# Weight splits in quarters, loads sorted by release, and attention filler spaced by TensorE columns

**Profiler page.** How to read it: one execution, slowest core, us unless ns; L and a number is a source line. 1 busy time by engine, 2 the same in 40 slices (tenths; PEclk the granted TensorE clock), 3 DMA queues, 4 the chain that set the end, 5 groups by cost and what they waited for, 6 DMA issues and landing times.

```text
span 2686.8 us, 33332 instructions
## 1 busy us (share of the span) xinstructions
PE 2378.2 (89%) x13977; PEld 1890.7 (70%) x13977; DVE 1607.8 (60%) x1792; ACT 1250.9 (47%) x1284; POOL 344.6 (13%) x197
## 2 busy tenths in 40 slices
PE   5888889989959999999938788899899699999997
PEld 4767778889946666666617677888899466666664
DVE  3433423324559999999725335233345699999995
ACT  3233223322237777777613323233231477777774
POOL 0000000000021222222110000000000222222221
PEclk9989998989969999999959889889899699999999
DMA  5322222121379999999632311111233799999993
GB/s 212 128 95 86 84 93 106 38 84 62 140 291 374 385 389 386 389 387 387 234 115 99 127 71 44 42 44 44 78 113 141 293 373 387 389 390 390 389 386 130
DMA packets 67542, 563.89 MB, mean 210 GB/s; under 512 B 13392, under 2 KB 15296, under 8 KB 30784
## 3 DMA queue, kind: packets, MB, share of 16 engines
q1 hardware_dynamic: 51488, 512.05, 49.1%
q0 software_dynamic: 14464, 44.46, 5.7%
q10 hardware_dynamic: 1440, 5.24, 0.5%
HBM read 540.09 MB, written 21.63 MB: 209 GB/s over the span
## 4 chain that ended last, share of the span: by engine, by line
PE 78%; DVE 8%; DMA 6%; ACT 3%; issue 3%; SPq 1%; POOL 0%; DVEq 0%; ACTq 0%; POOLq 0%
PE ps L1168 39%; PE ps L935 13%; PE ps L924 7%; PE ps L953 4%; PE ps L969 3%; DMA MW<-in_w_mod 3%; PE ps L1091 3%; PE ps L894 2%; DMA WR<-in_w_in_out 2%; PE ps L1141 1%; PE ps L867 1%; DVE WL L1467 1%; ACT WH L1180 1%; SPq L682 1%; PE ps L1068 1%
## 5 line engine op out<-in xcount | busy, mean ns | idle before, releaser
L1744 DVE TENSOR_TENSOR w_lo<-ER,w_hi 128x2048 fp32r<-128x2048 f32 x378 | 857.2, 2288 | 112.1 <-ACT w_hi L1180 111.5
L1180 ACT ACTIVATE w_hi<-ER 128x2048 fp32r<-128x2048 f32 x384 | 736.0, 1918 | 204.0 <-PE ps L1168 197.7
L1168 PE MATMUL ps<-w_hi,xT 128*80 128x512 f32 x2048 | 568.8, 395 | 2.1 <-DVE xT L1752 2.1
L1168 PEld LDWEIGHTS ps<-w_hi,xT 128*80 128x80 f32 x2048 | 301.9, 149 | 164.6 <-DVE xT L1752 2.6
L1168 PE MATMUL ps<-w_lo,xT 128*80 128x512 f32 x1024 | 319.1, 393 | 0.0
L1168 PE MATMUL ps<-w_hi,hT 128*80 128x512 f32 x1024 | 290.8, 397 | 2.3 <-DVE hT L1752 2.3
L935 PE MATMUL ps<-HTH,WH 128*128 128x320 f32 x768 | 254.5, 331 | 2.9 <-ACT GS L1343 2.9
L935 PE MATMUL ps<-HTH,WL 128*128 128x320 f32 x768 | 249.3, 325 | 0.0
L935 PE MATMUL ps<-HTL,WH 128*128 128x320 f32 x768 | 248.6, 324 | 0.0
L1168 PEld LDWEIGHTS ps<-w_lo,xT 128*80 128x80 f32 x1024 | 152.2, 149 | 85.4 <-issue 1.6
L1168 PEld LDWEIGHTS ps<-w_hi,hT 128*80 128x80 f32 x1024 | 150.6, 150 | 82.2 <-DVE hT L1752 2.7
(11 more groups left out here) (258 smaller groups left out, 3716.9 us busy)
## 6 DMA issues: line engine op xcount, KB each, us to landing
ER<-in_w_gate SPq DMA_DIRECT2D x64, 2048.0 KB, 11.7
ER<-in_w_up SPq DMA_DIRECT2D x64, 2048.0 KB, 11.5
ER<-in_w_down SPq DMA_DIRECT2D x64, 2048.0 KB, 9.9
WR<-in_w_in_out SPq DMA_DIRECT2D x46, 1024.0 KB, 4.9
MW<-in_w_mod SPq DMA_DIRECT2D x40, 1024.0 KB, 4.9
MWE<-in_w_mod SPq DMA_DIRECT2D x8, 1024.0 KB, 9.3
x_norm<-XM POOLq DMA_DIRECT2D x10, 512.0 KB, 3.0
M<-g_rows POOLq DMA_DIRECT2D x8, 512.0 KB, 8.4
```

Of the source, the lines that this page charges most:

```text
L1168: last = nc.tensor.matmul(ps[0:CT, bank + h], lhs[:, a, 2 * q + k], w[:, n % UB, k, 512 * h:512 * h + 512], start=q == 0 and k == 0 and i ...
L1180: copy = lambda out, src, **kw: nc.scalar.activation(out, src, ACT.Copy, **kw)
L1744: TT(w_lo[:, n % UB], raw_of(n)[2], w_hi[:, n % UB].bitcast(f32), ALU.subtract).then_inc(lo_ready, 1)
```

**Starting point.**

| what | value |
|---|---|
| median of three runs | 2693.68 us |
| profiled execution, its own time | 2688.64 us |
| span of that execution | 2686.8 us |
| PE, DVE, ACT, POOL busy | 2378.2, 1607.8, 1250.9, 344.6 us |
| mean granted TensorE clock | 0.93 |

**Reference program.**

```python
def trunk_layer(x, cond, P, l, ctx):
    mod = (silu(cond) @ w_mod + b_mod)                 # "mp", "ms"
    sh1, sc1, g1, sh2, sc2, g2 = split(mod, 6)
    h = rmsnorm(x, norm1_g) * (1 + sc1) + sh1          # "x", "sq", "ht"
    aq, ak, av, bu, bv, cq, ck, cv, gl = split(h @ w_in)   # "q" (7 units of 256 columns), "g" (12 units)
    ...                                                # normed heads, axial rotation: "ns", "nr", "na", "tab"
    ob = chunk_gmlp(bu, bv, ...)                       # "gelu", "bn", "sv", "ob"
    oa = windowed_attention(...); oc = block_attention(...)   # "qt", "s", "mt", "st", "pv", "nm", "nt"
    merged = sum(sigmoid(gl_i) * (o_i @ w_o_i))        # "g", "p"
    x = x + g1 * (merged @ w_out)                      # "o" (4 units)
    h2 = rmsnorm(x, norm2_g) * (1 + sc2) + sh2
    return x + g2 * expert_choice_moe(h2, ...)
```

**Modification.** A split is now four steps `("w", unit, i)` of two of the eight row blocks each, spread over the steps t = 1 to 4 of the unit before (in the gates over chunks 1 to 3), and TensorE waits for each quarter by itself. The loads of a layer are sorted by the matmul group that frees their place. The gain vector b_v_norm gets its own semaphore. At the head of layer 1 three modulation steps stand where eight stood, and the first two modulation loads go ahead of the wait for the experts' sums. "tab" moves from before the first "ht" to behind the first projection unit. In the attention the filler is spread by a weight per step.

```diff
+LOAD = {"st": 10, "pv": 9, "s": 6, "qt": 4, "mt": 4, "nt": 4, "nm": 0}
+
+def weave_by_load(main, fill):
+    total = sum(LOAD[m[0]] for m in main)
+    out, k, at = [], 0, 0
+    for m in main:
+        out.append(m)
+        at += LOAD[m[0]]
+        while k < len(fill) and (k + 1) * total <= at * len(fill) + total // 2:
+            out += fill[k]
+            k += 1
+    return out + [t for f in fill[k:] for t in f]
...
+    def part(wu, *parts):
+        return [("w", wu, i) for i in parts] if wu < WU else []
...
     if l:
-        s += [("w", 0), ("w", 1)]
+        s += part(0, 0, 1, 2, 3) + part(1, 0, 1, 2, 3)
...
-        s += [("ms", l, MC - 1), ("w", 0), ("w", 1)]
+        s += [("ms", l, MC - 1)] + part(0, 0, 1, 2, 3)
     else:
-        for i in range(8):
+        for i in range(3):
             s += mod()
         s += [("sq", 0), ("sq", 1)]
-    s += [("tab",), ("ht", 0)]
+    s.append(("ht", 0))
...
         s.append(("q", 0, t))
+        if l == 0 and t:
+            s += part(1, t - 1)
+    s.append(("tab",))
     for t in range(NT):
         s.append(("q", 1, t))
-        if t == 0:
-            s.append(("w", 2))
         s.append(("ns", 1, t))
         if t in (1, 3):
             s += mod()
+        if t:
+            s += part(2, t - 1)
...
                 # gates: parts 0 and 2 behind "p" of chunks 1 and 2, parts 1 and 3 ahead of "p" of 2 and 3
-                k = [("g", v, i // 2, i % 2)] + mod() + [("p", v, i // 2, i % 2)]
-                if i == 0:
-                    if QU + v + 1 < WU:
-                        k.append(("w", QU + v + 1))
-                    if v + 1 < GV:
-                        k.append(("wo", v + 1))
+                k = [("g", v, i // 2, i % 2)] + mod()
+                if i >= 2:
+                    k += part(QU + v + 1, 2 * i - 3)
+                k.append(("p", v, i // 2, i % 2))
+                if i in (1, 2):
+                    k += part(QU + v + 1, 2 * i - 2)
+                if i == 2 and v + 1 < GV:
+                    k.append(("wo", v + 1))
...
-    s += weave(c, f)
+    s += weave_by_load(c, f)
...
-    s += weave(a, f)
+    s += weave_by_load(a, f)
...
             s.append(("o", w, t))
-            if t == 0:
-                s.append(("w", QU + GV + w + 1))
-            if w == 0 and t == 2:
-                s.append(("w", WU - 1))
+            if t:
+                s += part(QU + GV + w + 1, t - 1)
+            if w == 0 and t:
+                s += part(WU - 1, t - 1)
...
-LOADS = [[k for k in ALL if k[0] == l and k[1] in ("mp", "w", "wo")] for l in range(DEPTH)]
+def released(k):
+    l, kind = k[:2]
+    first = FG[0, "mp", 0, MC - 1 - EARLY] if l == 0 else -1
+    if kind == "w":
+        b = w_before(l, k[2])
+        return first if b is None or l and k[2] < 2 else b
+    if kind == "mp":
+        if early(k):
+            return FG[0, "mp", 0, k[3] - EARLY] if k[3] >= EARLY else -1
+        return FG[MSLOT[MSN[k] - 1]] if MSN[k] else first
+    if kind == "wo":
+        return FG[l, "p", k[2] - 2, 1, 1] if k[2] >= 2 else FG[l, "mp", l, MC + 1] if l else first
+    return FG[l, "q", 0, NT - 1]
+
+LOADS = [sorted([k for k in ALL if k[0] == l and (k[1] in ("mp", "wo") or w_part(k))] + [(l, "vgain")], key=released)
+         for l in range(DEPTH)]
...
-                ahead = 2 if l else 0
+                ahead = 4 if l else 0
                 for k in LOADS[l][:ahead]:
                     load(k)
                 if l:
                     sp.wait_ge(added, ADDED[l])
...
                         for k in range(KB):
+                            if t == 0 and k % 2 == 0:
+                                pe.wait_ge(w_low, WN[l, "w", u, k // 2] + 1)
...
-                        copy(WH[s][:, :, :], WR[s][:, :, :]).then_inc(w_high, 1)
+                        c = slice(2 * i, 2 * i + 2)
+                        copy(WH[s][:, c], WR[s][:, c]).then_inc(w_high, 1)
```

More of the change, by code:

```diff
@@ L159, in steps @@
             s.append(("q", u, t))
-            if t == 0:
-                s.append(("w", u + 1))
             if t < 4:
                 s += mod()
+            if t:
+                s += part(u + 1, t - 1)
             if u == 2:
@@ L172, in steps @@
         s.append(("q", 4, t))
-        if t == 0:
-            s.append(("w", 5))
         if t == 1:
@@ L178, in steps @@
             s += mod()
+        if t:
+            s += part(5, t - 1)
         if t >= 2:
@@ L186, in steps @@
             k = [("q", u, t)]
[L187 to L190, removed]
             if t < 4:
                 k += mod()
+            if t:
+                k += part(u + 1, t - 1)
+            if t == 2 and u == 6:
+                k.append(("wo", 0))
             if sv:
@@ L332, with w_part @@
 E_SLOT_N = [len(range(s, E * FFC, ERING)) for s in range(ERING)]
+def w_part(k):
+    return k[1] == "w" and k[3] == 0
+def released(k):
[13 more added lines that the diff above has]
+         for l in range(DEPTH)]
 def build(nc, A, outs, scratch):
@@ L516, in build @@
         par_in = sem("par_in")
-        PARS = 11
+        vg_in = sem("vg_in")
+        PARS = 10
         const_ready = sem("const_ready")
@@ L616, in w_free @@
                 eng.wait_ge(fg_done, b + 1)
-        def W_NO(l, wu):
-            return WN[l, "w", wu]
         def raw_of(n):
@@ L670, in load @@
                                      ).then_inc(w_in[w_slot(l, wu)], 16)
+                    elif k[1] == "vgain":
+                        sp.wait_ge(hq_done, l * 4 * NT + 2 * NT)
+                        sp.dma_start(VGAIN[:, :], A["b_v_norm"][l:l + 1].to_broadcast([128, 256])).then_inc(vg_in, 16)
                     else:
@@ L688, in _ @@
                     sp.wait_ge(added, ADDED[l])
[L689 to L692, removed]
                 if l == 0:
@@ L696, in _ @@
                     ahead = EARLY
+                    for d in range(DEPTH):
+                        sp.dma_start(bcol[:, d], A["b_col"][d]).then_inc(col_in, 16)
+                        sp.dma_start(ncol[:, d], A["n_col"][d]).then_inc(col_in, 16)
                 par(ROPE[:, :, :, :], A["rope"])
@@ L708, in _ @@
                     load(k)
-                    if k[1] == "w" and k[2] == 2:
-                        sp.wait_ge(hq_done, l * 4 * NT + 2 * NT)
-                        par(VGAIN[:, :], A["b_v_norm"][l:l + 1].to_broadcast([128, 256]))
                 for m in range(E * FFC):
@@ L916, in _ @@
                             pe.wait_ge(ht_lo, l * NT + t + 1)
-                        if t == 0:
-                            pe.wait_ge(w_low, W_NO(l, u) + 1)
                         bank = bank_of(key)
@@ L928, in _ @@
                         _, v, s, h = tok
-                        if s == 0 and h == 0:
-                            pe.wait_ge(w_low, W_NO(l, QU + v) + 1)
                         bank = bank_of(key)
@@ L933, in _ @@
                         for k in range(KB):
+                            if s == 0 and h == 0 and k % 2 == 0:
+                                pe.wait_ge(w_low, WN[l, "w", QU + v, k // 2] + 1)
                             for i, (a, b) in enumerate(((WH, HTH), (WL, HTH), (WH, HTL))):
@@ L961, in _ @@
                         wu = QU + GV + w0
-                        if t == 0:
-                            pe.wait_ge(w_low, W_NO(l, wu) + 1)
                         bank = bank_of(key)
@@ L967, in _ @@
                         for k in range(KB):
+                            if t == 0 and k % 2 == 0:
+                                pe.wait_ge(w_low, WN[l, "w", wu, k // 2] + 1)
                             for i, (a, b) in enumerate(((MTH, WH), (MTH, WL), (MTL, WH))):
@@ L972, in _ @@
                     elif kind == "ws":
-                        pe.wait_ge(par_in, 16 * (l * PARS + PARS - 1))
+                        pe.wait_ge(par_in, 16 * (l * PARS + PARS))
                         t_bank(key)
@@ L1216, in _ @@
                     elif kind == "w":
-                        wu = tok[1]
+                        _, wu, i = tok
                         s = w_slot(l, wu)
-                        w_filled(act, l, wu)
-                        w_free(act, l, wu)
-                        copy(WH[s][:, :, :], WR[s][:, :, :]).then_inc(w_high, 1)
+                        if i == 0:
+                            w_filled(act, l, wu)
+                            w_free(act, l, wu)
+                        c = slice(2 * i, 2 * i + 2)
+                        copy(WH[s][:, c], WR[s][:, c]).then_inc(w_high, 1)
                     elif kind == "wo":
@@ L1463, in _ @@
                     elif kind == "w":
-                        wu = tok[1]
+                        _, wu, i = tok
                         s = w_slot(l, wu)
+                        c = slice(2 * i, 2 * i + 2)
                         dve.wait_ge(w_high, WN[key] + 1)
-                        TT(WL[s][:, :, :], WR[s][:, :, :], WH[s][:, :, :].bitcast(f32), ALU.subtract
-                           ).then_inc(w_low, 1)
```

(5 more changed lines are left out.)

**Outcome.** Faster: a run takes 3.9% less time than it did.

The changed kernel takes 2587.66 us (median of 4 runs, 2585.07 to 2593.93) against 2694.51 us before; the ratio is 0.9608, with a 95% interval of 0.9587 to 0.963. It is faster by some 106 us, and the forecast of 2588 us lies within 1 us of it. The terms of that forecast fared less well, which is what the rest is about.

What follows compares the result with a forecast made beforehand. The change lies in the two dense parts, where TensorE is busy but often held by a late weight or another engine. Terms 28 + 40 + 16 + 6 + 6 + 10 = 106 us give 2588 us, between 2548 and 2632.

Steps and rivals of the forecast that it cites:

- The head of layer 1: Between the experts' last sum and layer 1's first projection: three modulation steps, two loads already issued; 32 us less some 4.
- From the norm to the first projection: At the head of layer 1: the first projection starts some 13 us after the norm, at about 1372.
- the steps that move into later filler: Modulation steps moved from the head of layer 1 into later filler: some 4 us deducted from 32 us.
- The projection: Projection stage: four waits a layer of about 7 us on a modulation load; 20 us of 28 gained, 40 in all.
- sorted by release it should land in time: Projection stage: the modulation load, sorted by release, no longer queues behind a weight whose place is not yet free.
- The gates behind the attention: Where the gates begin, ScalarE stands 10.2 us on one weight; first quarter two chunks later gives 8 us a layer, 16 in all.
- The attention: TensorE idle 10.4 us of 67 at clock 0.95; shorter splits and new spacing give 5 to 10 us a layer or nothing; 10 summed.
- The head of layer 0: At the start of layer 0: some 6 us of table and split work is lost from the time.
- the output projections: Output projection of each layer: some 3 us less a layer, 6 in the sum.
- The way to a slower kernel: Weighted spacing leaves attention units without filler; TensorE waits some 3 us in each of 32, lower clock; about 2705 us; slower 0.03.

**Why the prediction was right in sum and wrong in its terms.**

The main cause of the measured 106 us is that loads of weights no longer hold TensorE in two places: the head of layer 1 gave 35.7 us and the projection 38.1 in the two layers. Another 23.4 us came in the attention, where the cause is argued by elimination only. At the head, the time from the last sum of the experts to the first projection was 50.4 us before and is 14.7 after, and with the head's edit alone (three modulation steps there and two loads issued ahead) the kernel fell from 2693.0 to 2663.1 us. In the projection two changes had to come together.

**The head of layer 1, forecast 28 us net, measured 35.7.** The forecast took four loads of about 5 us and their four products out of the chain, and that was right in kind. With the two loads put back behind the experts' sums the stretch grew from 14.7 to 33.3 us, so the early issue gave 18.6 us, and the fewer steps, with the tables out of the way, the other 17.1. Two terms were mis-sized. From the norm to the first projection the forecast took 13 us over from the kernel before, and it is 9.6 (1320.2 to 1329.8): mostly because the tables, 4.1 us of VectorE ahead of the first modulated tile, had moved away, which the forecast counted only in layer 0. And 4 us were deducted for the steps that move into later filler. With the head's edit alone the attention of layer 1 did grow by 4.2 us, but its projection fell by 5.2, so on balance nothing was lost.

**The projection, forecast 40 us in both layers, measured 38.1.** The stretch runs from the first product of the second unit to the scores of the first attention unit. The forecast laid its gain to the load order alone: a modulation load that queues behind a weight load whose place is not free. In layer 0 the cause is real: with the old order put back in the changed kernel, TensorE waited 16.2 us for it again, as against 16.3 before and none after, the stretch grew from 84.4 to 104.8 us (101.3 before), and the kernel took 2619.7 us. But the order alone, on the kernel before, gave 15 to 17 us in all and only 5.7 and 7.7 us in the two stretches, because VectorE still stood 25.5 us in layer 0 on whole splits of late weights, and TensorE then waited for evictions behind them. With the four quarters put one behind the other at the old, earlier place in the changed kernel 15 to 17 us were lost. So the step "sorted by release it should land in time", taken as enough, failed: the late weight held TensorE by two ways, directly and through VectorE, and a fix of one leaves the other standing. In layer 1 the order was not the only cure for the direct wait either: with the head's edit alone, whose three steps place each modulation product one projection group later, that wait went from 16.4 us to none, and the old order put back cost this stretch only 3.1 us in the one traced execution.

That the size was near all the same, 20 us a layer against 16.9 and 21.2, is partly luck. The forecast started from 28 us a layer, the length of four waits on the chain, of which TensorE stood idle for 16.3 in layer 0; and it left out the clock. Of the 16.9 us in layer 0, 11.0 are idle time (19.1 to 8.1 us) and 5.9 are shorter busy time for the same products (82.2 to 76.3 us), as the granted clock rose from 0.92 to 0.98.

**The gates behind the attention, forecast 16 us, measured none.** The stretch took 82.9 us before and 82.0 after in layer 0, and 81.3 and 82.2 in layer 1. The failed step is that a wait of 10.2 us on the chain for a weight was read as 10 us of idle TensorE. TensorE's timeline of the kernel before, in that wait (from 590.0 to 600.2 us), shows what it was:

```profile
599.46 0.31 PE L953 MATMUL ps<-OAH,WOH 128*128 128x320 f32 x1
...
600.63 0.31 PE L953 MATMUL ps<-OAL,WOH 128*128 128x320 f32 x1
603.20 0.41 PE L935 MATMUL ps<-HTH,WH 128*128 128x320 f32 x1 [2.26 <-ACT GS L1343]
```

TensorE multiplied almost through the whole wait and stood 2.3 us for the eviction behind it. The rest of the 5.0 us of idle time in that stretch (82.90 - 77.86) is the wait for the merge ahead of the output projection, 2.8 us in either layer, which is still there after the change (3.2 us in layer 0). So at most 2.3 us were to be had in layer 0, and in layer 1, where the same eviction held TensorE for 0.6 us, almost nothing; a busy time longer by 1.0 and 1.4 us at a clock of 0.98 gave part of it back. The chain names who was waited for; what there is to gain is the idle time of the engine that sets the pace.

**The attention, forecast 10 us, measured 23.4.** The forecast named shorter splits and the weighted spacing. The spacing did not make the gain: with the filler by steps in the changed kernel the whole took 2583.0 us, no slower, and the attention was 3.5 and 0.2 us shorter still. The load order alone left the attention as it was, by its trace (414.6 and 393.0 us, against 414.7 and 393.0 before), the head's edit alone made that of layer 1 longer by 4.2 us, and with the old load order in the changed kernel the attention was still 10.0 and 12.6 us shorter than before. That leaves the quarters and the later place of the small output weights. The quarters are the likeliest source, since ScalarE and VectorE no longer stand in one piece on a weight between two reductions, but they were not run without the other parts, and with all four put at the old place the attention lost only 2.3 and 4.2 us. What share is theirs stays open.

**Small terms.** The head of layer 0 gave 7.4 us where 6 were forecast; the output projections 2.4 where 6 were. The way to a slower kernel, attention units left without filler, did not come about: the second attention of the two layers became only 1.4 and 3.1 us longer.

That the sum came out within 1 us is partly chance: 16 us forecast for the gates, 3.6 of those for the output projections and 1.9 of those for the projection did not come, and 3.4 were lost where nothing was forecast, while 13.4 in the attention, 7.7 at the head of layer 1 and 1.4 at that of layer 0 came on top.

**What to carry to other kernels.**

Where one queue issues loads in list order, sort them by the moment that frees their place, and give engines that wait for a landed weight short pieces late in their list: in the first layer's projection the short pieces without the order gave none of the 16.9 us, and the order without the pieces 5.7, because a late weight held TensorE by two ways. Moving the use of a late load one group later can end the direct wait as well (16.4 us to none in the second layer). A serial chain of load and use at a layer's head is worth as much as its length (50.4 us to 14.7), so issue its loads while the layer before still works. Size a gain by the idle time of the pacing engine in the stretch, not by the length of a wait on the chain.

**What the runs showed of the hardware.**

TensorE's waits cost twice here. In the projection of layer 0 its clock was at its lower level, 1.2 GHz, in part of the stretch before the change (granted 0.92 on average, with four stalls of some 4 us each) and in little of it after (0.98); the same products took 82.2 us and 76.3 us of busy time. The Trainium skill, page "TensorE: Matmul & The Clock Gate", part 1, says that the throttled state is the default and activity releases it; the rise from 0.92 to 0.98 as 11.0 us of idle time went agrees.

Splitting a 128 x 2048 subtraction in four costs VectorE 20% more: 2288 ns for the whole and 686 ns for a quarter, so 4 x 686 = 2744 ns.
